# Five raw weight tiles from the late modulations on, and work placed elsewhere in the mixer of a hybrid diffusion step

**Profile.** How to read it: one execution, slowest core, us unless ns; L and a number is a source line. 1 busy time by engine, 2 the same in 40 slices (tenths; PEclk the granted TensorE clock), 3 DMA queues, 4 the chain that set the end, 5 groups by cost and what they waited for, 6 DMA issues and landing times.

```text
span 546.4 us, 11306 instructions; the slowest of 8 cores (538.0 to 546.4 us)
## 1 busy us (share of the span) xinstructions
PE 490.9 (90%) x3774; PEld 421.0 (77%) x3774; DVE 318.7 (58%) x832; ACT 241.3 (44%) x495; POOL 75.5 (14%) x132
## 2 busy tenths in 40 slices
PE   0468799978998898899999999999899999999994
PEld 0347678766887676799888888989899999866663
DVE  2576778888788165163376768644543334665654
ACT  2363743944825624823635353542211122455542
POOL 0011320000000000001232032302013343200003
PEclk9998899998999999989999999999999999999998
DMA  7999211424135766677455354496577777687701
GB/s 205 339 332 306 101 49 39 127 55 138 49 100 161 207 202 192 214 242 243 151 155 155 117 151 122 173 268 233 167 229 247 240 236 235 211 283 250 239 1 48
DMA packets 28534, 98.50 MB, mean 180 GB/s; under 512 B 3520, under 2 KB 5056, under 8 KB 27328
## 3 DMA queue, kind: packets, MB, share of 16 engines
q1 hardware_dynamic: 26752, 93.88, 54.3%
q10 hardware_dynamic: 1728, 3.92, 2.4%
HBM read 96.87 MB, written 0.92 MB: 179 GB/s over the span
## 4 chain that ended last, share of the span: by engine, by line
PE 62%; DVE 18%; DMA 7%; issue 5%; SPq 3%; ACT 3%; DVEq 1%; POOL 1%; ACTq 0%; POOLq 0%
PE bank L916 13%; PE bank L230 7%; DVE xc L1690 6%; PE bank L231 6%; PE bank L232 6%; PE bank L626 5%; PE bank L790 4%; PE bank L806 3%; DMA mod_w<-in_w_mod 3%; PE bank L946 3%; PE bank L558 3%; PE bank L882 3%; PE bank L665 2%; DMA w_raw<-in_w 2%; DVE r L1715 2%
## 5 line engine op out<-in xcount | busy, mean ns | idle before, releaser
L916 PE MATMUL bank<-h,w_late 128*128 128x162 f32 x512 | 70.9, 300 | 0.0
L916 PEld LDWEIGHTS bank<-h,w_late 128*128 128x128 f32 x512 | 70.7, 189 | 0.0
L2075 DVE TENSOR_TENSOR w_lo<-w_late,w_hi 128x1024 fp32r<-128x1024 f32 x32 | 39.0, 1225 | 27.4 <-ACT w_hi L1371 27.2
L1371 ACT ACTIVATE w_hi<-w_late 128x1024 fp32r<-128x1024 f32 x32 | 33.8, 1060 | 25.6 <-PE bank L232 25.5
L230 PE MATMUL bank<-h_lat_hi,w_lo 128*128 128x512 f32 x96 | 39.6, 413 | 2.2 <-ACT rstd_wide L1028 1.3
L230 PE MATMUL bank<-w_hi,h_lat_lo 128*128 128x256 f32 x128 | 38.0, 297 | 1.1 <-DVE w_lo L1623 1.1
L231 PE MATMUL bank<-h_lat_lo,w_hi 128*128 128x512 f32 x96 | 38.0, 396 | 0.0
L232 PE MATMUL bank<-h_lat_hi,w_hi 128*128 128x512 f32 x96 | 37.9, 395 | 0.0
L231 PE MATMUL bank<-w_lo,h_lat_hi 128*128 128x256 f32 x128 | 36.7, 287 | 0.0
L232 PE MATMUL bank<-w_hi,h_lat_hi 128*128 128x256 f32 x128 | 36.5, 286 | 0.0
L1690 DVE SCALAR_TENSOR_TENSOR xc<-lx_padded,vecs_sb,xc 128x164 f32<-128x164 f32 (+1 forms) x80 | 33.4, 484 | 1.7
(11 more groups left out here) (265 smaller groups left out, 1155.6 us busy)
## 6 DMA issues: line engine op xcount, KB each, us to landing
w_late<-in_w SPq DMA_DIRECT2D x72, 512.0 KB, 5.1
w_raw<-in_w SPq DMA_DIRECT2D x52, 512.0 KB, 4.8
mod_w<-in_w_mod SPq DMA_DIRECT2D x8, 1024.0 KB, 18.7
w_raw_more<-in_w SPq DMA_DIRECT2D x12, 512.0 KB, 4.1
x_lat_raw<-in_x_lat SPq DMA_DIRECT2D x2, 2048.0 KB, 19.7
w_raw<-in_w_slot SPq DMA_DIRECT2D x7, 512.0 KB, 5.0
lru_w_sb<-in_lru_w ACTq DMA_DIRECT2D x4, 640.0 KB, 4.2
w_raw_more<-in_w_slot SPq DMA_DIRECT2D x5, 512.0 KB, 3.9
```

The source lines that it names most:

```text
L916: ins = mm(g.bank[bk.bank(("ff1", m))][:, 0:OWN + 2], g.late[:, n % LATE_RING, k * P:(k + 1) * P], g.h2[:, k, :], start=k == 0, stop=k == ...
L1371: do(g.w_hi[:, j % 3, :], g.late[:, n % LATE_RING, :], ACT.Copy).then_inc(g.ff2_hi, 1)
L2075: tt(g.w_lo[:, j % 3, :], g.late[:, (KT + FF_BLOCKS + j) % LATE_RING, :], g.w_hi[:, j % 3, :].bitcast(F32), ALU.subtract).then_inc(g.ff2_l ...
```

**Timings so far.**

| what | us |
|---|---|
| median of 3 runs | 549.12 |
| profiled execution, its own time | 547.98 |
| span of its slowest core (core 0) | 546.4 |
| spans of cores 1 to 7 | 541.7, 540.5, 544.8, 544.9, 538.1, 538.0, 542.8 |
| TensorE busy in the span | 490.9 (90%) |
| VectorE, ScalarE, GpSimd busy | 318.7, 241.3, 75.5 |

**Computes.**

```python
h = rms_norm(x, gain1) * (1 + sc1) + sh1          # sh, sc, g: rows of silu(cond) @ w_ada + b_ada
proj = h @ w_in                                   # q, f, v, gate, lx, lg
q, logf, v -> hgrn2_chunkwise in two directions -> o (4 heads)
xc = dwconv_centred(lx, conv_w, conv_b)
r, i = sigmoid(block_diag(xc, wa) + ba), sigmoid(block_diag(xc, wx) + bx)
log_a = -8 * r * softplus(-lam);  a = exp(log_a)
u = sqrt(-expm1(2 * log_a)) * (i * xc)            # h_t = a_t h_(t-1) + u_t, in two directions
mix = concat(rms_norm(o) * silu(gate), (h_f + h_b) * gelu(lg)) @ w_out
x = x + g1 * mix
h = rms_norm(x, gain2) * (1 + sc2) + sh2
x = x + g2 * (square(relu(h @ w_ff1)) @ w_ff2)
y = rms_norm(x, final_gain)
```

**Modification.** Ring: `FIRST_WIDE` moves from the first q tile to the first tile of modulation part 3, the two extra raw tiles lie over split slot 0 and wait for the last v unit of the first half; f tiles 0 and 2 go in split slot 2; `pos_own` moves by 8 KB. One modulation tile is loaded before lx tile 3. TensorE: lx piece (3, 0) goes before gates 1, gates 3 go one v unit earlier, and output tile 4 is begun before the last two heads. ScalarE: two small activations go behind the chunks; decays and roots of tiles 1, 2 and 3 change places with units beside them. VectorE: the low part of the last v tile is made two taps before the end of convolution 3.

```diff
@@ -62,7 +62,7 @@
     return ([("fs", SLOTS * h + i) for i in range(SLOTS)] + [("fm", h), ("ada", 8 * 5 + 2 * h), ("f", h), ("ada", 8 * 5 + 2 * h + 1)])
 
 
-STREAM = ([("lx", 0), ("lx", 1), ("lx", 2), ("v", 0), ("v", 1), ("lx", 3)] + ada_part(2)[:6] + [("v", 2)] + ada_part(2)[6:] + [("v", 3)]
+STREAM = ([("lx", 0), ("lx", 1), ("lx", 2), ("v", 0), ("v", 1)] + ada_part(2)[:1] + [("lx", 3)] + ada_part(2)[1:6] + [("v", 2)] + ada_part(2)[6:] + [("v", 3)]
           + ada_part(3) + ada_part(4) + [("q", j) for j in range(8)] + f_tiles(0) + f_tiles(1) + f_tiles(2) + f_tiles(3)
           + [("gate", j) for j in range(4)] + [("lg", j) for j in range(4)])
 SHARED = [t for t in STREAM if t[0] != "fs"]
@@ -78,7 +78,7 @@
 HALF_K = KT // 2
 COND_COLS = 32
 RAW, MORE_RAW, LATE_RING = 3, 2, 12
-FIRST_WIDE = STREAM.index(("q", 0))
+FIRST_WIDE = STREAM.index(("ada", 24))
 
 
 def ring():
@@ -97,7 +97,7 @@
 
 PLACE = {("lx", 0): (0, None), ("lx", 1): (2, None), ("lx", 2): (1, None), ("v", 0): (0, ("lx", 0, 2)),
          ("v", 1): (2, ("lx", 1, 2)), ("lx", 3): (1, ("lx", 2, 2)), ("v", 2): (1, ("lx", 3, 2)), ("v", 3): (2, ("v", 0, 9)),
-         ("f", 0): (0, ("v", 0, 9)), ("f", 1): (1, ("v", 1, 9)), ("f", 2): (0, ("f", 0, 2)), ("f", 3): (1, ("f", 1, 2))}
+         ("f", 0): (2, ("v", 1, 9)), ("f", 1): (1, ("v", 1, 9)), ("f", 2): (2, ("f", 0, 2)), ("f", 3): (1, ("f", 1, 2))}
 V_PAIRS = slice(0, 3, 2), slice(1, 3)
 
 
@@ -124,6 +124,7 @@
 BATCHES = 2
 
 OUT_EARLY = 4
+OUT_ASIDE = 4
 T_COLS, T_LAT = 2 * OWN, 2 * NL
 
 
@@ -169,7 +170,7 @@
     units += [("v", 0, i) for i in range(5, 10)] + [("v", 1, i) for i in range(10)]
     units += [("q", j) for j in range(8)] + [("f", h, i) for h in range(HEADS) for i in range(3)]
     units += [("gate", j) for j in range(4)] + [("lg", j) for j in range(4)]
-    units += [("out", m) for m in range(KT) if m != OUT_EARLY - 1] + [("ff1", m) for m in range(FF_BLOCKS)] + [("ff2", i) for i in range(3)]
+    units += [("out", m) for m in range(KT) if m not in (OUT_EARLY - 1, OUT_ASIDE)] + [("ff1", m) for m in range(FF_BLOCKS)] + [("ff2", i) for i in range(3)]
     return units
 
 
@@ -182,7 +183,7 @@
             + level(0, 1) + adds(1) + level(0, 2, 3, 4) + keys(2) + level(0, 5) + adds(2) + level(0, 6)
             + [("diag", 1)] + level(1, 0) + [("o", 0)] + level(1, 1) + [("osum", 0)] + keys(3) + level(1, 2) + [("kx", 0)] + level(1, 3)
             + adds(3) + level(1, 4, 5, 6)
-            + [("dx", 0), ("o", 1), ("osum", 1), ("kx", 1), ("dx", 1), ("sum2",), ("yt", 0), ("yt", 1), ("yt", 2), ("sum3",)])
+            + [("dx", 0), ("o", 1), ("osum", 1), ("out", OUT_ASIDE), ("kx", 1), ("dx", 1), ("sum2",), ("yt", 0), ("yt", 1), ("yt", 2), ("sum3",)])
 
 
 class Banks:
@@ -303,12 +304,12 @@
         states = m.low
         self.state = {d: own(f"state{d}", [P, 2, HEADS, P]) for d in range(DIRS)}
         self.lru_h = own("lru_h", [P, HEADS, OWN])
-        self.pos_own = at("pos_own_sb", [P, 4, 2 + GRID_W], m.low)
+        self.pos_own = at("pos_own_sb", [P, 4, 2 + GRID_W], m.low + 8 * KB)
         w_at = m.low
         self.w_hi, self.w_lo = own("w_hi", [P, 3, D_MODEL], F32R), own("w_lo", [P, 3, D_MODEL], F32R)
 
         self.raw = own("w_raw", [P, RAW, D_MODEL])
-        self.raw_more = [at(f"w_raw_more{i}", [P, D_MODEL], w_at + (12 * i + 8) * KB) for i in range(MORE_RAW)]
+        self.raw_more = [at(f"w_raw_more{i}", [P, D_MODEL], w_at + 12 * i * KB) for i in range(MORE_RAW)]
         third_pad = m.low
         self.masks = own("masks_sb", [P, 1 + LEVELS, P])
         self.k_mixed = own("k_mixed", [P, T_COLS])
@@ -474,7 +475,7 @@
         if RING_BEFORE[n] is not None:
             wait_consumed(STREAM[RING_BEFORE[n]])
         elif n >= RAW:
-            bk.wait_full(sp, ("v", 1, 9))
+            bk.wait_full(sp, ("v", 0, 9))
         source = a["w_slot"][tile[1]] if tile[0] == "fs" else a["w"][SHARED.index(tile)]
         sp.dma_start(g.raw_tile(tile), source).then_inc(g.raw_in[RING_SLOT[n]], 16)
         if n == 1:
@@ -765,13 +766,14 @@
             if (half, i) == (1, 5):
                 turn(3)
             if (half, i) == (0, 4):
+                lx(3, 0)
                 gates(1)
-                for p in range(3):
-                    lx(3, p)
+                lx(3, 1)
+                lx(3, 2)
             if (half, i) == (0, 9):
                 gates(2)
                 turn(2)
-            if (half, i) == (1, 7):
+            if (half, i) == (1, 6):
                 gates(3)
     for j in range(8):
         own_unit("q", j)
@@ -892,11 +894,13 @@
             output_sums(1)
     for m in range(OUT_EARLY):
         out(m, heads01)
+    out(OUT_ASIDE, [*rglru, *heads01])
     own_keys(1)
     for m in range(OUT_EARLY):
         out(m, heads23)
     own_adds(1)
-    for m in range(OUT_EARLY, KT):
+    out(OUT_ASIDE, heads23)
+    for m in range(OUT_EARLY + 1, KT):
         out(m, [*rglru, *heads01, *heads23])
 
     def norm_sums(name, made):
@@ -1210,15 +1214,14 @@
         modulate_context(chunk)
         for p in (1, 2):
             shift_latent(chunk, p)
-        if chunk == 1:
-            act.wait_ge(g.small_dve, 3)
-            do(g.small[:, 0, :], g.small[:, 5, :], ACT.Sigmoid).then_inc(g.small_act, 1)
-            do(g.small[:, 7, :], g.small[:, 6, :], ACT.Exp, scale=-1.0).then_inc(g.small_act, 1)
         if chunk == 2:
             hi(2)
         if chunk < CHUNKS - 1:
             rows(ADA_PARTS[chunk + 1])
     lru_weights(0)
+    act.wait_ge(g.small_dve, 3)
+    do(g.small[:, 0, :], g.small[:, 5, :], ACT.Sigmoid).then_inc(g.small_act, 1)
+    do(g.small[:, 7, :], g.small[:, 6, :], ACT.Exp, scale=-1.0).then_inc(g.small_act, 1)
     lx_out(0, 0)
     lx_out(0, 1)
     lx_out(0, 2)
@@ -1236,40 +1239,38 @@
     gap_root(0)
     for i in range(1, 5):
         v_out(0, i)
+    lx_out(3, 0)
     gates_out(1)
     decays(1)
-    for p in range(3):
-        lx_out(3, p)
-        if p == 0:
-            gap_root(1)
+    gap_root(1)
+    lx_out(3, 1)
+    lx_out(3, 2)
     hi(6)
     for i in range(5, 10):
         v_out(0, i)
     hi(7)
     rows(2)
     gates_out(2)
+    decays(2)
     v_out(1, 0)
-    decays(2)
-    for i in range(1, 4):
+    v_out(1, 1)
+    gap_root(2)
+    for i in range(2, 5):
         v_out(1, i)
-    gap_root(2)
-    v_out(1, 4)
     rows(3)
-    for i in range(5, 8):
+    v_out(1, 5)
+    v_out(1, 6)
+    gates_out(3)
+    decays(3)
+    for i in range(7, 10):
         v_out(1, i)
-    gates_out(3)
     for d in range(DIRS):
         act.dma_start(g.state[d][:, 0, :, :], a["state_hgrn"][d]).then_inc(g.states_in, 16)
-    v_out(1, 8)
-    decays(3)
-    v_out(1, 9)
     rows(4)
+    gap_root(3)
     act.wait_ge(g.conv, SLOTS * CONV_N)
     act.dma_start(g.masks[:, :, :], a["masks"]).then_inc(g.masks_in, 16)
-    for j in range(3):
-        q_out(j)
-    gap_root(3)
-    for j in range(3, 8):
+    for j in range(8):
         q_out(j)
 
     def before(h, i):
@@ -1681,6 +1682,8 @@
                 for part in range(3):
                     bk.wait_full(dve, ("gates", t - 2, ax, part))
         for tap in range(TAPS):
+            if t == 3 and tap == TAPS - 2:
+                lo(7)
             for at, n, to, r in CONV_PIECES:
                 out, lx = g.xc[t % 2][:, to:to + n], pad[:, at + tap:at + tap + n]
                 w = g.v_("conv_w", (r * HEADS + t) * TAPS + tap)
@@ -1977,7 +1980,6 @@
     scans(1)
     lo(6)
     convolve(3)
-    lo(7)
     modulation(2)
     inputs(2)
     join(2)
```

**After the run.** Change in run time: -2.5%.

| | before | after |
|---|---|---|
| median, us | 549.12 (5 runs) | 535.76 (5 runs) |
| ratio, 95% interval | 1 | 0.9749 (0.9712 to 0.9787) |
| span of the slowest core | 546.4 | 533.0 |
| mean span of the 8 cores | 542.15 | 530.96 |
| TensorE busy on the slowest core | 490.9 | 489.1 |

The kernel is faster, by 13.4 us in the medians and by 13.8 us in the ratio (2.51% of 549). In one of the five runs before (569.81 us) and two of the five after (590.03 and 601.07 us) one die ran slower; the medians count these runs and the ratio leaves them out.

A forecast was written before the change was run, and what follows sets the result against it. TensorE's matmuls were taken as the bound, with only waits and slow clock to recover: 12.5 us plus about 2.1 makes 14.6 on core 0, less 3 for the slowest core, 11.6 us, giving 537.5 us, between 532 and 543.

The forecast's parts named there:

- The terms on core 0: Waits removed from TensorE, 12.5 us, plus about 2.1 us of slow clock: 14.6 us on core 0.
- The new order of loads: Modulation stage: the blocked raw slot no longer causes the 2.9 us weight-load wait, the longest of four.
- The load waits behind it: Late modulations and first own projection: five raw slots let loads run ahead of three other waits and the 2.0 us one.
- The slow clock behind the wait of 2.0 us: Granted clock 0.78 for about 4 us, part of about 2.1 us coming back behind the two longest waits.
- The two table loads moved away from the modulation rows: Row turns: moving them gives 1.0 of 2.6 us, since they come back later before the first convolution.
- The low part of the last v tile: Part 7 of the split, moved into the convolution, takes away the 1.1 us wait for w_lo.
- the lx piece ahead of the gates: Gate products of tile 1: one lx piece fills a wait set by VectorE's scans, 1.0 of 2.1 us counted.
- Output tile 4: Before the last two heads: beginning this tile there fills 1.0 of a 1.5 us wait.
- 3 us taken off because the slowest core counts: Core 4, at 544.9 us, has shorter waits, so core 0's 14.6 us gain became 11.6 us.
- The strongest way to be slower: VectorE and ScalarE chain feeding gate products: two more us per tile, no slot gain, about 556 us; slower had chance 0.02.

**Why the prediction came out right, and which of its steps did not.**

**The main cause.** The change took 13.8 us from 549 us (ratio 0.9749; 549.12 to 535.76 us in the medians). No computation went, only waits of TensorE and the slow clock behind them, in four places. First, two small activations of ScalarE, each with a table load, stood ahead of the copy of the modulation rows for which TensorE waited; moved behind the modulation stage, and nothing else changed, they brought 4.3 us (544.53 us, ratio 0.9922). Second, weight tiles are loaded into five raw slots instead of three from the late modulations on; with three slots up to the q projections again the changed kernel took 541.67 us, 6.4 us more. Third, one piece of the product for lx tile 3 runs ahead of the gate products of tile 1, and VectorE makes the low part of the last v tile earlier; these two give 2.2 us between them in their stage. Fourth, output tile 4 is begun before the last two heads, in a stage that is 1.6 us shorter. These figures come to 14.5 us, 0.7 us more than the whole; the first two are of the slowest core and carry about 1.5 and 3 us of uncertainty, the last two are means of the cores in profiled executions. The 537.5 us that were forecast lie 1.7 us above the measured median and inside the range. That the number is so near is luck, since the errors of single terms cancelled.

**The terms on core 0, on which the sum was made.** 14.6 us were forecast there and 15.1 us came (546.4 to 531.3 us). Up to the first convolution 1.0 us was forecast and 3.5 us came. From there to the second half of v it was 6.2 us (2.9 of a load wait, 1.2 of slow clock behind it, 1.1 of a wait for a low part, 1.0 of the gates) and 2.4 us came. In the late modulations and the q projections it was 6.4 us and 7.8 us came; in the stage of the output tiles 1.0 us, and 1.6 us came.

**The new order of loads was to take away the wait of 2.9 us for a raw tile: wrong as a gain.** The wait does go, but with the old order of loads put back the changed kernel had a ratio of 0.976 against 0.9749 (535.79 us). That wait had slack behind it: TensorE runs into the wait for the gates of tile 1, whose end hangs on VectorE's scans, and on core 0 waits 0.30 us there with the load wait and 3.19 us without it. The next limit, the gates of tile 2, comes at the same time in both (166.75 and 166.50 us): ahead of them ScalarE makes the high part of the last v tile, from 163.00 and 162.74 us on, and with the old order it waits 1.47 us for that tile to land. Neither the 2.9 us nor the slow clock behind it (granted 0.88 and 0.69 in two stretches of 4 us) belonged in the sum; on cores with and without such a slow stretch the end of the stage is set further on.

**The load waits behind it (3.5 us in the late modulations, 2.0 us at the first own projection out of the extra slots, 0.9 us of slow clock, 6.4 us together): right in size, partly wrong in place, and partly by luck.** With three raw slots again up to the q projections the changed kernel is 6.4 us slower. But the sum was made on one core, and the mean span of the cores over all runs rose by only 4.0 us (531.0 to 535.0); the rest is that the slowest core stood 4.9 instead of 2.2 us above the mean. And only 0.35 us was lost in the late modulations in the mean of the cores, against 3.6 us in the q projections. The slow clock behind the wait of 2.0 us was counted at half: it was 0.78 in one stretch of 4 us and 0.79 in the next, 1.7 us and not 0.9. Of the 1.9 us that the late modulations gained (46.37 to 44.48 us), about 1.0 us comes neither from the raw slots nor from the low part, since with both put back this stage was 45.35 us; the gates of tile 3 one unit earlier, or the decays and roots in other places, are left for it, and it stays open which.

**The two table loads moved away from the modulation rows (1.0 of 2.6 us): the term that was most too small.** Only the 2.1 us wait was theirs, and it went whole; the other 0.5 us is still there. It was argued that the loads would come back ahead of the first convolution. They did not: on core 0 VectorE was busy with low parts until 78.9 us, and ScalarE had ended the second table load at 78.65 us. And the clock behind this wait was overlooked: granted 0.70 and 0.87 in the two stretches of 4 us, 1.7 us. The stage gained 3.8 us from before to after, and 3.1 us with these activations moved alone. The Trainium skill, page "TensorE: Matmul & The Clock Gate", section "HAM oscillation — how this bites in real kernels", tells the same of waits for DMA: they put TensorE back to the low clock. The trace agrees that a slow clock follows a wait; here the wait was 2.1 us long and for ScalarE.

**The low part of the last v tile (1.1 us) and the lx piece ahead of the gates (1.0 of 2.1 us): each wrong alone, right together.** 2.1 us were forecast for the two and the stage gained 2.2 us in the mean of the cores, but the two do not simply add. With the low part put back behind the convolution the stage is 2.8 us longer (89.79 us, where the kernel before had 89.21) and the kernel 3.2 us slower (537.95 us): once TensorE arrives earlier, the wait for the low part is 2.2 us and no longer 1.1. With the lx piece put back behind the gates the wait there is 5.9 instead of 3.2 us, and the stage is 4.0 us longer, of which an estimated 1.3 us is the lower clock of the chip that this run came to. So either of the two alone brings nothing, and it is not the old wait that bounds the piece: the end of the wait for the gates stands fixed behind the first convolution, 48.4 us before and 48.9 us after, and the whole piece of 3.6 us fits ahead of it. Not all of the 3.6 us is gained, since the gates of tile 2 come next. The slow clock behind the longer wait (granted 0.94 and 0.63, 1.7 us) is not what holds it back: with the old order of loads core 0 had no slow stretch there, and its stage was 86.47 us against 86.51.

**Output tile 4 (1.0 of 1.5 us): close.** The wait of 1.5 us is gone and the stage is 1.6 us shorter, 22.54 to 22.64 us in every kernel on the first chip that has the new order and 24.2 and 24.3 us in the two that have not. This part was not put back by itself.

**3 us taken off because the slowest core counts: right in direction, too much.** Core 0, the slowest before, gained 15.1 us, and the slowest core of each profiled execution 13.4 us (546.4 to 533.0, now core 3), so 1.7 us and not 3 had to come off. Against the mean of the cores the slowest one gained more (13.4 against 11.2 us), since the load waits that spread the cores are gone: the slowest core stood 4.4 us above the mean in the kernel before, 4.9 us with three raw slots put back and 2.2 us after.

**The strongest way to be slower** (a longer chain of VectorE and ScalarE that feeds the gate products, 556 us) did not come: on core 0 the chain from the first convolution to the first scans is 45.4 us before and 45.5 us after, and up to the products with the gates of tile 2, behind the low part that was moved into the convolution, 89.1 and 89.5 us.

**What to carry to other kernels.**

A row of waits is not a sum of gains. For each wait ask what the waiting engine meets next: if that is a wait whose end another engine's chain fixes, then removing the first is worth nothing (2.9 us here), while work moved ahead of the fixed point, or a piece taken out of the chain, can be worth more than the wait that shows, up to the next fixed point (two parts with 2.1 us in the sum were each worth nothing without the other). Count the granted clock of the stretches behind every wait, not only behind the longest, and in the next stretch too (a wait of 2.1 us had a slow stretch behind it here, one of 1.4 us had none), and look for anything that stands ahead of a short link between engines, such as a table load that could be made in idle time. Where cores load weights side by side and their waits differ, look at the slowest core and the mean apart: the deeper ring was worth 6.4 us on the slowest core here and 4.0 us in the mean.

**What the hardware showed that was not expected.**

- A wait of 2.1 us was followed by stretches of granted clock 0.70 and 0.87, almost as costly (1.7 us) as itself. Behind the waits of 2.9 and 2.0 us in the kernel before and of 3.19 us in the changed one, the granted clock of two neighbouring stretches cost the same 1.7 us each.
- A wait of 2.79 us, with the old order of loads put back, was followed by granted clock 1.00 on core 0, while the wait of 3.19 us in the changed kernel was followed by 0.94 and 0.63. What decides it stays open.
- The kernel before took 548.97 us on one chip and 565.19 us on another; on the other the profiled executions of two experiments had mean granted clocks of 0.93 to 0.96 per core, against 0.98 to 0.99, and their feed-forward took 161.5 instead of 148.3 us.
